# Attention: the order of two VectorE writes of a key piece

## What was changed

The write of the rotated rows goes ahead of the wait for the key matmul (`k_ps`) and behind the wait for the load of the scale (`rkb`). The write from PSUM comes second, and it now carries the signal `kh`.

```diff
             if e[0] == "k":
                 _, h, s = e
                 kh, cs = Kh2[h % 2], slice(s * 1024, (s + 1) * 1024)
+                dve.wait_ge("rkb%d" % (mk % 2), mk)
+                v.tensor_tensor(out=kh[64:96, cs], in0=KRS[64:96, cs], in1=rkb[mk % 2][64:96, :], op=ALU.mult)
                 dve.wait_ge("k_ps", h * 8 + s)
-                dve.wait_ge("rkb%d" % (mk % 2), mk)
                 v.scalar_tensor_tensor(out=kh[0:64, cs], in0=pair3(e)[0:64, :], scalar=gg[:, 0:1], in1=rkb[mk % 2][0:64, :],
-                                       op0=ALU.mult, op1=ALU.mult)
-                v.tensor_tensor(out=kh[64:96, cs], in0=KRS[64:96, cs], in1=rkb[mk % 2][64:96, :], op=ALU.mult).then_inc(*C.inc("kh", mk))
+                                       op0=ALU.mult, op1=ALU.mult).then_inc(*C.inc("kh", mk))
                 mk += 1
```

## The program it belongs to

```python
kv = (rms_norm(c_kv, g_kv_a) @ w_kv_b).reshape(B, S, H, 64 + 64)
k_nope, v = kv[..., :64], kv[..., 64:]
k_r = jnp.broadcast_to(k_rope[:, :, None, :], (B, S, H, 32))
k = rms_norm(jnp.concatenate([k_nope, k_r], axis=-1), g_kn)
k = jnp.concatenate([k[..., :64], rope(k[..., 64:], positions)], axis=-1)
s = jnp.einsum('bhqd,bhkd->bhqk', q, k) * scale
p = jax.nn.softmax(s, axis=-1)
o = jnp.einsum('bhqk,bhkv->bhqv', p, v)
```

## Where the time went without the edit

| what | value |
|---|---|
| time, median of 3 (lowest to highest) | 2777.74 us (2716.84 to 3052.97) |
| the profiled execution: time / span of the slowest core | 2703.0 / 2701.5 us |
| busy share of the span: PE, DVE, ACT, POOL | 88%, 42%, 55%, 13% |
| from 900 to 1000 us: PE, DVE, ACT busy | 92.92, 37.37, 92.08 us |
| granted TensorE clock from 900 to 1000 us | 0.99 of full |
| exponential, L985 | x1024, 955.8 us busy |
| write from PSUM, L998 / of the rotated rows, L1000 | x64, 1276 / 1217 ns |

### Its profile

How to read it: one execution, slowest core, us unless ns; L and a number is a source line. 1 busy time by engine, 2 the same in 40 slices (tenths; PEclk the granted TensorE clock), 3 DMA queues, 4 the chain that set the end, 5 groups by cost and what they waited for, 6 DMA issues and landing times.

```text
span 2701.5 us, 36770 instructions; the slowest of 8 cores (2689.4 to 2701.5 us)
## 1 busy us (share of the span) xinstructions
PE 2369.8 (88%) x11834; PEld 1060.5 (39%) x11834; DVE 1123.4 (42%) x1703; ACT 1497.5 (55%) x2189; POOL 352.4 (13%) x428
## 2 busy tenths in 40 slices
PE   1466789887999999999999999988799989999998
PEld 0233444442333433433343333444444434444443
DVE  2655666666424332433343213466433343231313
ACT  1754445545999989999999996355412132101010
POOL 0133101000000000000000002567500001011110
PEclk9678999998999999999999999999899999999999
DMA  8432344412101110101011211101232232343536
GB/s 184 157 110 67 107 143 145 137 36 83 49 22 35 37 47 22 46 26 42 28 40 38 49 16 32 16 1 15 45 54 38 32 106 28 31 46 34 46 37 142
DMA packets 126328, 160.11 MB, mean 59 GB/s; under 512 B 76592, under 2 KB 79168, under 8 KB 125248
## 3 DMA queue, kind: packets, MB, share of 16 engines
q1 hardware_dynamic: 52864, 120.74, 14.9%
q0 software_dynamic: 73280, 37.03, 11.9%
HBM read 185.58 MB, written 8.66 MB: 72 GB/s over the span
## 4 chain that ended last, share of the span: by engine, by line
PE 64%; DVE 13%; ACT 7%; issue 6%; POOL 5%; DMA 4%; SPq 0%; DVEq 0%; ACTq 0%; POOLq 0%
PE psum L82 36%; PE psum L962 12%; PE psum L974 11%; ACT pt L985 4%; DVE Kh L1000 3%; DVE Kh L998 2%; DVE rec L1025 1%; DMA yT<-f 1%; POOL gS L1130 1%; PE psum L946 1%; DMA xs<-xT 1%; DMA posi<-posT 1%; POOL rr L1176 1%; POOL OBt L1181 1%; PE psum L528 1%
## 5 line engine op out<-in xcount | busy, mean ns | idle before, releaser
L985 ACT ACTIVATE pt<-psum 128x1024 bf16<-128x1024 f32 x1024 | 955.8, 1128 | 84.9 <-PE psum L962 75.1
L974 PE MATMUL psum<-pt,Vp 128*128 128x512 bf16 x2048 | 613.0, 380 | 0.7 <-ACT pt L985 0.7
L962 PE MATMUL psum<-OA,Kh 96*128 96x512 bf16 x1024 | 309.4, 383 | 28.6 <-DVE Kh L1000 25.0
L962 PE MATMUL psum<-QTodd,Kh 96*128 96x512 bf16 x1024 | 304.9, 378 | 18.1 <-DVE Kh L1000 18.1
L974 PEld LDWEIGHTS psum<-pt,Vp 128*128 128x128 bf16 x2048 | 170.2, 97 | 291.5 <-issue 176.4
L1695 ACT ACTIVATE f<-psum 128x512 f32<-128x512 f32 x88 | 52.5, 597 | 350.9 <-PE psum L82 350.9
L998 DVE SCALAR_TENSOR_TENSOR Kh<-psum,gg,rkb 64x1024 bf16<-64x1024 f32 x64 | 81.6, 1275 | 362.9 <-PE psum L946 360.0
L1025 DVE RECIPROCAL rec<-psum 64x512 f32<-64x512 f32 x32 | 107.3, 3355 | 258.3 <-PE psum L974 258.1
L82 PE MATMUL psum<-x1n,wgu 128*128 128x512 bf16 x960 | 210.0, 381 | 0.0
L82 PE MATMUL psum<-wvall,xgb 128*128 128x512 bf16 x768 | 174.7, 381 | 0.0
L962 PEld LDWEIGHTS psum<-OA,Kh 96*128 96x128 bf16 x1024 | 97.5, 98 | 162.9 <-issue 58.7
(11 more groups left out here) (242 smaller groups left out, 2995.6 us busy)
## 6 DMA issues: line engine op xcount, KB each, us to landing
xs<-xT SPq DMA_DIRECT2D x192, 256.0 KB, 4.5
xr<-xR SPq DMA_DIRECT2D x64, 512.0 KB, 4.7
rkb<-rkd SPq DMA_DIRECT2D x64, 384.0 KB, 3.8
yT<-f SPq DMA_DIRECT2D x32, 256.0 KB, 3.9
wgu<-wgu POOLq DMA_DIRECT2D x30, 256.0 KB, 6.8
w<-w POOLq DMA_DIRECT2D x8, 512.0 KB, 8.7
wgu_c<-wgu POOLq DMA_DIRECT2D x14, 256.0 KB, 7.3
wdn<-wdown POOLq DMA_DIRECT2D x16, 224.0 KB, 6.1
```

The source lines that it names most:

```text
L962: m = pe.e.matmul(pair3(e)[:, i * 512:(i + 1) * 512], lhsT=Kh2[h % 2][:, kt * 128:(kt + 1) * 128], rhs=QT(h)[0:96, qb * TB:(qb + 1) * TB], ...
L974: m = pe.e.matmul(po3(u), lhsT=Vp[:, kt, (h % 2) * 64:(h % 2) * 64 + 128], rhs=pt3[n % 3][:, i * 512:(i + 1) * 512], start=(kt == 0), stop ...
L985: a.activation(out=pt3[n % 3][:], in_=pair3(("s", n))[:], func=AF.Exp).then_inc(*C.inc("exp", n))
```

## A guess before measuring

It took the attention stage as bound by TensorE and ScalarE, both nearly full, a stall of one soon emptying the other. Gains of 25 and 6 us, 31 us, off the stated 2777.7 us gave 2746 us, range 2662 to 2765 us.

## Measured

Faster: a run takes 1.4% less time than it did.

The changed kernel took 2685.86 us in the median of four runs (2670.59 to 2688.71), the kernel before 2750.07 us in the median of four (2716.84 to 3052.97). The ratio is 0.9861 with a 95% interval of 0.9813 to 0.9909: 1.4% faster, less than 2%. Over the cores at 0.954 or above the median span was 2696.4 us before (nineteen executions run beside the experiments) and 2664.3 us after (the four here), 32.1 us less.

What follows compares the result with a forecast made beforehand.

Steps and rivals of the forecast that it cites:

- The regular pieces: Attention stage, key pieces with VectorE idle time ahead: seven in eight gain about 0.5 us, over seven heads 25 us.
- The first head: Attention stage, the first head's pieces, four turns apart: they add 6 us of gain.
- The piece behind a reciprocal: Attention stage, VectorE held up by reciprocal and multiply: piece starts late without idle time, stall of 1.90 us stays.
- The count of one in eight: Attention stage: the share of key pieces that a reciprocal and its multiply delay, which gain nothing.
- The other side: Rotated rows ahead of the PSUM read delay it 1.2 us where VectorE is late; all 64 pieces: about 78 us, 2855 us.
- The point forecast of 2746 us: Whole kernel: predicted time, taken from the stated 2777.7 us; within 2% had chance 0.88.
- The sum of 31 us: Attention stage: 25 us from seven pieces in eight and 6 us from the first head, 1.1%.

## Review

### Why the time fell by 1.4%

**The main cause.** TensorE writes a PSUM pair again only when VectorE has released it, and for each of the 64 key pieces the release came after two writes of 1.27 and 1.22 us. The change does the 1.22 us ahead of the key matmul, in time that VectorE sat idle, 360 us ahead of 54 pieces in the whole stage. TensorE's standing for the pair fell from 54.8 to 23.0 us, the attention stage from 1025.7 to 994.6 us, the span by 32.5 us. With both writes behind the key matmul but in the new order the kernel took as long as before (ratio 0.9996, stalls 54.8 us). With the old order and a release straight after the read of PSUM it took 0.9822 of the time before, with stalls of 10.2 us. The first shows that it is the running ahead, the second that it is the release of the pair.

**The regular pieces.** The prediction had seven pieces in eight lose a stall of about 0.5 us over seven heads, 25 us in all. TensorE's stalls ahead of scores fell from 43.1 to 16.2 us, 26.9 us, of which 26.3 us were such pieces. Right.

**The first head.** The prediction gave 6 us to the first head's pieces, four steps apart. The stalls ahead of value pieces fell from 11.7 to 6.8 us, 4.9 us: five waits of 0.99 us went, and the first of 6.8 us, which holds VectorE's wait for the first load of the scale, stayed.

**The piece behind a reciprocal.** Once per head VectorE is held up by a reciprocal and its multiply (3.36 and 0.68 us), and the prediction left the piece behind them its stall of 1.90 us. It measured 1.80 to 1.92 us after, seven times, 13.1 of the remaining 16.2 us. With the pieces issued away from the reciprocals, 1.5 us was left. The count of one in eight was close but not exact: the piece at step 68 also meets a reciprocal, that of step 63, and in every other head it kept a stall of about 0.24 us, once of 0.90 us.

**The other side.** The prediction feared that the rotated rows, now ahead of the PSUM read, would delay it where VectorE comes late, up to 78 us. That did not occur, and the step was wrong in itself: the pair was released only after both writes, so where VectorE is late their sum is the same in either order, and a later read moves no release. The wait for the scale's load cost 2.8 us once, as before.

**Nothing else filled the gap.** ScalarE was busy 92.1 us of 100 before, so a second limit could have taken the gain. Its idle time behind TensorE fell with the stalls, from 75.1 to 49.0 us. From 900 to 1000 us it was busy 95.1 us after the change, with stalls of 0.90 and 1.92 us in that stretch; in the next 100 us, which hold no stall for a key piece, it was busy 99.2 us.

**The step that was off.** The point forecast of 2746 us was taken from a stated median of 2777.7 us, of three executions that reached from 2716.84 to 3052.97 us, 75 us above the profiled one; it came out 60 us above the 2685.86 us measured. The sum of 31 us, 1.1%, stands against 1.4% by ratio (0.9% to 1.9%) and 32.5 us by span. The base was mis-sized, not the mechanism: the profiled execution of 2703 us less 31 us gives 2672 us, and the changed kernel's profiled execution took 2670.59 us.

**What was luck.** That this comes out within 2 us is partly luck. The prediction had nothing for TensorE's clock or for the cost of starting an exponential after a wait. On the core compared here the clock fell six times in the stage and not three, about 5.1 us of work lost, and ScalarE's fewer starts gave back an estimated 4.5 us (both in the last section). On another core of the same execution the clock fell only twice, and there the stage was 987.8 us long, 37.9 us less than before.

The duration of the rotated write can be had from a formula too. The Trainium skill, "VectorE: DVE Perf Modes", section "The TRN2 errata — SBUF-src ops pay a fixed extra latency per instruction", gives (N+151)/0.96 ns for an fp32 `tensor_tensor`; for N = 1024 that is an estimate of 1224 ns. The trace agrees within 0.6%, with 1217 ns, though one of the two inputs and the output here are bf16.

### What to carry to other kernels

Where one engine releases a buffer after several operations, ask which of them really touch the buffer: what doesn't can run ahead, in the idle time before the buffer's data come, or behind a release of its own. The release of its own was worth more here (a median span of 2641.1 us against 2664.3 us on cores at the same clock), since it also helps where the engine comes late and has no idle time to run ahead in. Idle time on average says little: look at what the engine does just before each piece, since two pieces in eight here stood behind 4 us of other work.

### What the runs showed of the hardware that was not expected

**A stall inside full work can cost twice.** Behind a 1.92 us stall of TensorE at 981.87 us, at a key piece that followed a reciprocal, two matmuls took 1.01 us where they take 0.59 us elsewhere. Windows of the changed kernel, core 3 (the granted clock stands third from the end):

```profile
970.00:982.00 12.00, 10.08 (x46) 4.01 (x45) 7.11 (x6) 10.59 (x12) 0.00 (x0) 1.00 0.20 56
982.00:984.00 2.00, 2.00 (x6) 0.65 (x5) 0.38 (x1) 0.96 (x1) 0.00 (x0) 0.50 0.57 170
984.00:986.00 2.00, 2.00 (x8) 0.82 (x7) 0.00 (x0) 1.08 (x2) 0.00 (x0) 0.67 0.07 27
986.00:988.00 2.00, 2.00 (x11) 0.90 (x10) 0.00 (x0) 1.97 (x3) 0.00 (x0) 1.00 0.00 0
```

The clock fell from full (2.4 GHz) to half (1.2 GHz) just after the stall and came back within 5 us; the missing part of the clock, summed over the 5 us windows around it, is 1.7 us of work. On this core it followed six of the seven stalls of 1.8 to 1.9 us, on core 5 of the same execution two of the seven, and on the traced core before three of the seven (1.90 to 2.02 us; the three were of 1.90 us). With the rotated rows written twice it followed five of the seven stalls of 3.1 to 3.2 us. It never followed a stall of 0.56 us. What decides among the long ones, no run here shows. The two cores agree on the price: core 5's exponentials reached over 987.8 us, 6.8 us less than core 3's, for four drops fewer, 1.7 us each. With the separate release and with the pieces moved, from 660 to 1640 us no window of 5 us fell below full clock, and that is part of why they gained more than the stalls they took away.

The Trainium skill, "TensorE: Matmul & The Clock Gate", section "What's actually happening", says that a gate passes only a part of the clock's pulses, by how busy TensorE has been, with 1.2 and 2.4 GHz as its two levels; both levels and the fall after idle time are in this trace.

**ScalarE pays a little for each new start.** In the traces a lone exponential takes 1.02 us and two in a row 1.94 us, so one that follows another takes 0.92 us. The change took the times that ScalarE waited for scores from 91 to 46, at 0.10 us each 4.5 us. With 31.8 us fewer stalls and three clock drops more (5.1 us) that sums to 31.2 us, against 31.1 us measured. The sum is worked out, no run isolated this term, and for the two faster variants it comes out 2 to 4 us too high against the kernel before; with the separate release 3.0 us of that are stalls for value pieces, which rose from 3.6 to 6.6 us.
